# Two transformer blocks on one core: gate copies issued from ScalarE's queue, and three more places for gathered expert rows

**Profile.** How to read it: one execution, slowest core, us unless ns; L and a number is a source line. 1 busy time by engine, 2 the same in 40 slices (tenths; PEclk the granted TensorE clock), 3 DMA queues, 4 the chain that set the end, 5 groups by cost and what they waited for, 6 DMA issues and landing times.

```text
span 2135.3 us, 32826 instructions
## 1 busy us (share of the span) xinstructions
PE 2012.5 (94%) x13084; PEld 1841.6 (86%) x13084; DVE 1381.9 (65%) x2724; ACT 601.8 (28%) x1171; POOL 652.2 (31%) x631
## 2 busy tenths in 40 slices
PE   9999999599999998979999959999999899999999
PEld 9878899599999887868689959999988888777887
DVE  7467499577754545348839957775453646877885
ACT  3455411133200000026531113330000204765554
POOL 1000002699843433100100368984343320000000
PEclk9999999799999999989999989999999999999999
DMA  7546589899999999824457989999999993343565
GB/s 263 179 146 204 176 285 366 298 372 376 367 409 408 409 409 409 334 69 154 143 185 259 366 311 367 379 367 410 409 409 406 409 394 106 104 153 115 182 197 167
DMA packets 168951, 612.40 MB, mean 287 GB/s; under 512 B 19600, under 2 KB 19776, under 8 KB 168544
## 3 DMA queue, kind: packets, MB, share of 16 engines
q1 hardware_dynamic: 107712, 391.63, 50.4%
q0 software_dynamic: 60368, 217.38, 26.8%
q10 hardware_dynamic: 720, 1.31, 0.2%
HBM read 606.89 MB, written 1.05 MB: 285 GB/s over the span
## 4 chain that ended last, share of the span: by engine, by line
PE 47%; DMA 22%; DVE 9%; issue 2%; POOL 2%; ACT 1%; ACTq 0%; DVEq 0%
PE ps L985 15%; DMA plain<-in_peer_v 11%; DMA big<-in_peer_v,big 8%; PE ps L1016 8%; PE ps L689 4%; PE ps L772 3%; PE ps L725 2%; PE ps L728 2%; PE ps L692 2%; PE ps L732 2%; PE ps L972 2%; PE ps L761 2%; DMA big<-in_peer_ur,big 1%; DVE big L2341 1%; PE ps L824 1%
## 5 line engine op out<-in xcount | busy, mean ns | idle before, releaser
L1016 PE MATMUL ps<-big,plain 128*128 128x160 f32 x2752 | 406.1, 305 | 17.1 <-DMA plain<-in_peer_v 12.9
L1016 PEld LDWEIGHTS ps<-big,plain 128*128 128x128 f32 x2752 | 383.5, 193 | 39.1 <-DMA plain<-in_peer_v 20.9
L2514 DVE SCALAR_TENSOR_TENSOR big<-big 128x1024 f32<-128x1024 f32 x188 | 241.4, 1284 | 256.5 <-DMA big<-in_peer_v,big 255.8
L985 PE MATMUL ps<-big,plain 128*128 128x160 f32 x2496 | 358.4, 303 | 3.8 <-DMA plain<-in_peer_u 3.8
L985 PEld LDWEIGHTS ps<-big,plain 128*128 128x128 f32 x2496 | 346.8, 192 | 4.0 <-issue 4.0
L2094 DVE TENSOR_TENSOR lo<-raw,hi 128x1024 fp32r<-128x1024 f32 (+1 forms) x195 | 236.0, 1219 | 107.3 <-ACT hi L1495 106.8
L3196 POOL DMA_INDIRECT big<-in_peer_v,big x192 | 186.3, 970 | 325.0 <-DVE big L2514 296.2
L3196 POOL DMA_INDIRECT big<-in_peer_ur,big x192 | 222.3, 1158 | 171.4 <-DVE big L2508 111.1
L2508 DVE CUSTOM_DVE_ANT_0 big<-big 128x1024 f32<-128x1024 f32 x192 | 234.9, 1241 | 60.5 <-DMA big<-in_peer_ur,big 60.4
L1495 ACT ACTIVATE hi<-raw 128x1024 fp32r<-128x1024 f32 (+1 forms) x195 | 204.8, 1055 | 154.1 <-PE ps L732 53.3
L985 PE MATMUL ps<-big,plain_in_xs 128*128 128x160 f32 x1600 | 227.6, 300 | 0.0
(11 more groups left out here) (406 smaller groups left out, 2433.9 us busy)
## 6 DMA issues: line engine op xcount, KB each, us to landing
plain<-in_peer_v SPq DMA_DIRECT2D x172, 512.0 KB, 18.1
plain<-in_peer_u SPq DMA_DIRECT2D x156, 512.0 KB, 6.8
plain_in_xs<-in_peer_u SPq DMA_DIRECT2D x100, 512.0 KB, 7.1
plain_in_xs<-in_peer_v SPq DMA_DIRECT2D x84, 512.0 KB, 22.8
raw<-in_ret_vg SPq DMA_DIRECT2D x32, 512.0 KB, 4.1
raw<-in_peer_q SPq DMA_DIRECT2D x24, 512.0 KB, 3.5
raw<-in_ffn_up SPq DMA_DIRECT2D x22, 512.0 KB, 3.7
raw<-in_ffn_down SPq DMA_DIRECT2D x22, 512.0 KB, 3.4
```

The costliest lines, as they stand in the source:

```text
L985: ins = e.matmul(u.view[:, j * DENSE:(j + 1) * DENSE], w[:, k, :], Peer.xT[:, k, :], start=k == 0, stop=k == 7)
L1016: ins = e.matmul(us[b // 2].view[:, b % 2 * DENSE:(b % 2 + 1) * DENSE], w[:, b * 128:(b + 1) * 128], experts[:, k, :], start=k == 0 and b ...
L2514: e.scalar_tensor_tensor(out=sums, in0=rows, scalar=w, in1=sums, op0=ALU.mult, op1=ALU.add).then_inc(s_looked, 1)
```

**Timings so far.**

- median of 3 runs: 2133.24 us
- profiled execution, its own time: 2137.1 us
- its span, first to last instruction: 2135.3 us
- TensorE busy: 2012.5 us (94%)
- VectorE, GpSimd, ScalarE busy: 1381.9, 652.2, 601.8 us
- moved by DMA: 612.40 MB, mean 287 GB/s
- mean granted TensorE clock: 0.982
- expert part of layer 0, u pass / v pass: about 290 to 594 us / 594 to 912 us

**Computes.**

```python
q = (xc @ w_q).reshape(128, 8, 2, 128)
sc = einsum('thpd,hpnd->thpn', q, subkeys)
s1, i1 = top_k(sc[:, :, 0], 16); s2, i2 = top_k(sc[:, :, 1], 16)
cand = s1[..., :, None] + s2[..., None, :]
top, pos = top_k(cand, 16)
idx = take_along_axis(cidx, pos)          # 128 experts for each token
gate = softmax(top)                       # over 16 of each head
act = gelu(einsum('ted,td->te', u[idx], xc))
out = einsum('te,ted->td', gate * act, v[idx])
```

**Patch.** Three things are edited. (1) The six gate copies go from GpSimd's list to ScalarE's, after step c = 22; GpSimd's wait for list and gate copies goes from before gather 15 to before build 0, behind gathers up to 26; the four list copies go to behind gather 8. (2) Fetched rows get nine places, of which the last three are the three places of `raw`; `ROW_SLOTS` says which gather goes where, and from q = 126 on only the six in `big` are used. (3) Before SyncE's queue loads the next stage's first unit into `raw`, it waits until row 125 has been read (`looked(l, 126)`: 126 looks done).

```diff
-N_PLAIN, N_FIRST, N_ROWS, LATE = 10, 6, 6, 6
+N_PLAIN, N_FIRST, N_ROWS, IN_RAW, LATE = 10, 6, 9, 3, 6
+ROW_SLOTS = [q % 9 if q < 126 else (q - 126) % 6 for q in range(192)]
@@ peer_schedule
-            gathers += [q + N_ROWS] * len(steps[c, j])
+            gathers += [q + N_ROWS - (3 if i < 2 else 0) for i in steps[c, j]]
@@ rows_landed
-            m = 2 * LISTS * l + q
-            return s_row[m % N_ROWS], 16 * (m // N_ROWS + 1)
+            slot = ROW_SLOTS[q]
+            return s_row[slot], 16 * (l * ROW_SLOTS.count(slot) + ROW_SLOTS[:q + 1].count(slot))
@@ class Peer
-            rows = several(R, N_ROWS, UNIT)
+            rows = several(R, N_ROWS - IN_RAW, UNIT) + [raw[:, i, :] for i in range(IN_RAW)]
@@ act, peer
+                    if c == LISTED - 1:
+                        e.wait_ge(s_gate, 2 * l + 1)
+                        gate = Peer.sel[0][2].rearrange("p h k -> p (h k)")
+                        pairs_out(e, Peer.gate, gate, s_lgate)
+                        fourths_out(e, Peer.gate, gate, s_lgate)
@@ dve, look
-                    rows, i = Peer.rows[(2 * LISTS * l + q) % N_ROWS], q % LISTS
+                    rows, i = Peer.rows[ROW_SLOTS[q]], q % LISTS
@@ pool, look_up
-                m, i = 2 * LISTS * l + q, q % LISTS
-                if q >= N_ROWS:
-                    e.wait_ge(*looked(l, q - N_ROWS + 1))
-                e.indirect_dma_start(out=Peer.rows[m % N_ROWS], out_offset=None, in_=table,
+                slot, i = ROW_SLOTS[q], q % LISTS
+                if slot in ROW_SLOTS[:q]:
+                    e.wait_ge(*looked(l, max(n for n in range(q) if ROW_SLOTS[n] == slot) + 1))
+                e.indirect_dma_start(out=Peer.rows[slot], out_offset=None, in_=table,
...
@@ pool, beside_experts
                 e.wait_ge(s_list, 96 * l + 32)
-                early = N_ROWS + sum(len(LOOKS_AT[c, j]) for c in range(GATED) for j in range(2))
-                for q in range(early):
+                for q in range(N_ROWS):
                     look_up(l, q)
-                fourths_out(Peer.idx, Peer.listed, s_list)
-                e.wait_ge(s_gate, 2 * l + 1)
-                gate = Peer.sel[0][2].rearrange("p h k -> p (h k)")
-                pairs_out(Peer.gate, gate, s_lgate)
-                fourths_out(Peer.gate, gate, s_lgate)
-                e.wait_ge(s_list, 96 * (l + 1))
-                e.wait_ge(s_lgate, 96 * (l + 1))
-                q = early
+                fourths_out(e, Peer.idx, Peer.listed, s_list)
+                q = N_ROWS
                 for i in range(GROUPS):
                     while q < GATHERS[i]:
                         look_up(l, q)
                         q += 1
+                    if i == 0:
+                        e.wait_ge(s_list, 96 * (l + 1))
+                        e.wait_ge(s_lgate, 96 * (l + 1))
                     build(l, i)
@@ sp
                     if i in (215, 220, 225):
+                        if i == 215:
+                            e.wait_ge(*looked(l, 126))
                         n += 1
                         unit_load(n)
```

More of the change, by code:

```diff
@@ L446, in flat, with pairs_out, fourths_out @@
             return a.rearrange("p a t -> p (a t)")
+        def pairs_out(e, dst, src, done):
+            for s in range(2):
+                e.dma_start(dst[64 * s:64 * s + 64, 0:PAIRS], src[0:64, 64 * s:64 * s + 64]).then_inc(done, 16)
+        def fourths_out(e, dst, src, done):
+            for s in range(4):
+                e.dma_start(dst[32 * s:32 * s + 32, PAIRS:LISTS], src[64:LOOKED, 32 * s:32 * s + 32]).then_inc(done, 16)
         class Ret:
@@ L3192, in look_up @@
                 table = A[f"peer_ur{l}"] if q < LISTS else A[f"peer_v{l}"].rearrange("n p d -> (n p) d")
-                m, i = 2 * LISTS * l + q, q % LISTS
-                if q >= N_ROWS:
-                    e.wait_ge(*looked(l, q - N_ROWS + 1))
-                e.indirect_dma_start(out=Peer.rows[m % N_ROWS], out_offset=None, in_=table,
+                slot, i = ROW_SLOTS[q], q % LISTS
+                if slot in ROW_SLOTS[:q]:
+                    e.wait_ge(*looked(l, max(n for n in range(q) if ROW_SLOTS[n] == slot) + 1))
+                e.indirect_dma_start(out=Peer.rows[slot], out_offset=None, in_=table,
                                      in_offset=bass.IndirectOffsetOnAxis(ap=Peer.idx[:, i:i + 1], axis=0)
-                                     ).then_inc(s_row[m % N_ROWS], 16)
-            def pairs_out(dst, src, done):
-                for s in range(2):
-                    e.dma_start(dst[64 * s:64 * s + 64, 0:PAIRS], src[0:64, 64 * s:64 * s + 64]).then_inc(done, 16)
-            def fourths_out(dst, src, done):
-                for s in range(4):
-                    e.dma_start(dst[32 * s:32 * s + 32, PAIRS:LISTS], src[64:LOOKED, 32 * s:32 * s + 32]).then_inc(done, 16)
+                                     ).then_inc(s_row[slot], 16)
             def copies(l):
@@ L3234, in beside_experts @@
                 e.wait_ge(s_idx, l + 1)
-                pairs_out(Peer.idx, Peer.listed, s_list)
+                pairs_out(e, Peer.idx, Peer.listed, s_list)
                 e.wait_ge(s_list, 96 * l + 32)
-                early = N_ROWS + sum(len(LOOKS_AT[c, j]) for c in range(GATED) for j in range(2))
-                for q in range(early):
+                for q in range(N_ROWS):
                     look_up(l, q)
-                fourths_out(Peer.idx, Peer.listed, s_list)
-                e.wait_ge(s_gate, 2 * l + 1)
-                gate = Peer.sel[0][2].rearrange("p h k -> p (h k)")
-                pairs_out(Peer.gate, gate, s_lgate)
-                fourths_out(Peer.gate, gate, s_lgate)
-                e.wait_ge(s_list, 96 * (l + 1))
-                e.wait_ge(s_lgate, 96 * (l + 1))
-                q = early
+                fourths_out(e, Peer.idx, Peer.listed, s_list)
+                q = N_ROWS
                 for i in range(GROUPS):
```

**Outcome.** Run time went down by 1.3%.

The changed kernel takes 2105.98 us (median of 4 runs, 2103.07 to 2106.88). The kernel before, run on the same chip beside it, takes 2132.89 us (median of 4, 2131.4 to 2135.03). The ratio is 0.9871, 95% interval 0.9854 to 0.9888: 26.9 us faster, with an interval of about 24 to 31 us. The forecast was 2096 us, 37.5 us faster, range 2081 to 2114. The profiled execution took 2105.74 us with a span of 2104.0 us. Before, it was 2137.1 and 2135.3 us, which is 4.2 us above that kernel's median, so the two traces differ by 31.3 us where the medians differ by 26.9.

The account below looks back on a forecast made before the run. GpSimd's wait behind the gate copies was taken to bound the u passes, DMA the v pass. Gains of 19.6 us in layer 0 and 17.9 in layer 1, together 37.5, took the median 2133.2 to 2096 us, range 2081 to 2114.

Parts of the forecast that it names:

- the wait on GpSimd's queue held four engines: First spread of each u pass: GpSimd's wait for the copies delays rows and builds; TensorE waits 23.0 and 21.9 us.
- The upper bound that I gave for a pace of 2.9 us: Rows in the u pass 2.9 instead of 2.62 us apart: 8 us more in both layers, 2104 us.
- the rival that 7 us are lost there: GpSimd writes gathers 15 to 26 slowly, 1.98 us each; build 0 at 394.0, 7 us more a layer, 2110; chance 0.16.
- what should cost nothing: Places in `raw`, SyncE's wait for look 126, the switch to six places and copies on ScalarE: no time lost.
- The idle DMA time: Unused DMA time in the u passes, 34.8 and 31.7 us: up to some 32 us a layer can be kept.
- Gathers 9 to 26: Before the first spread: without the wait for copies, TensorE's wait shrinks to 3.7 us in layer 0, 3.4 in layer 1.
- the 3.7 us of waiting in the sum: Layer 0's first spread: TensorE arrives at 383.3 and waits for VectorE's build 0 until 387.0.
- the sum: Gains and losses of both layers added: 19.6 us in layer 0 and 17.9 in layer 1, together 37.5 us.
- What is late next: Spread 4: GpSimd's build 4, behind row 27, is done at 408.3, TensorE there at 405.0; 3.3 us charged each layer.
- I take it that waits of 3 to 4 us leave it full: TensorE's clock after the first spread stays full, so slow matmuls become fast: 2.3 us won in layer 0, 1.4 in layer 1.
- three more rows ahead: End of the u pass: three more rows fetched in idle DMA time, 1.3 us a layer, bounds nothing to 3.8 us.

Follow-up runs that it names:

- e3: Changed kernel with gathers 6 to 8 waiting for looks 0 to 2, so the first burst is six gathers, not nine: 2096.70 us, ratio 0.9839.
- the fastest kernel: Changed kernel with a first burst of six gathers and gathers only six ahead before all 40 builds, nine places kept: 2086.13 us, ratio 0.9792.

**Why the prediction was right, and why it promised 10 us too much.**

**Right: the wait on GpSimd's queue held four engines.** Both waits of the earlier trace rows are gone, and the runs with one half each show that it took both the places and the copies' new queue. Even the numbers of the chain hold: row 20 was read at 385.16 us (forecast 384.9), VectorE's build 0 ended at 386.70 + 0.68 = 387.4 (387.0), and look 27 started at 403.31 us (403.3). The pace of rows 19 to 27 was (403.31 - 382.60) / 8 = 2.59 us each, as I had chosen from the earlier trace rows (2.62), not 2.9. Look 17 itself began at 379.35 us and not at 377.06, behind the turned list that came late; its row had landed by then, and VectorE had to wait for row 19 again, so that nothing of this delay was left at row 20. That it hid there is luck. (The upper bound that I gave for a pace of 2.9 us was added up wrongly: a later first spread also brings TensorE later to the fifth, so it is some 6 us in both layers and 2102, not 8 and 2104. Nothing hung on it.) GpSimd's slow gathers did occur (1.67 to 1.97 us for six of the twelve) and build 0 on it ended at 387.1 us instead of 382.0, but this was still no later than VectorE's, so the rival that 7 us are lost there did not decide at this place.

**Right: what should cost nothing.** The places in `raw` and SyncE's wait for look 126, the change of places at q = 126, and the copies on ScalarE all cost nothing that the trace shows. The idle DMA time was a true measure of what can be kept: the v pass began earlier and did not take longer.

**Wrong: "Gathers 9 to 26" were costed, gathers 6 to 8 were not.** I had three more gathers go out at once and priced this at nothing, because they fill idle places. They stop TensorE for 3.5 us and lower its clock, so that the turn came 6.1 us late and the first spread at 389.22 us, instead of 387.0 at the end of a wait of 3.7 us. Most of the delay fell where I had TensorE wait anyway, so the 3.7 us of waiting in the sum became 0, and yet the spread was 2.2 us later than it said. The whole price, with the clock, is 6.1 us by the run with six ahead and the burst of nine against that without; e3's edit in the changed kernel brings 9.3.

**Near in size by luck, wrong in cause: "What is late next".** I charged 3.3 us in each layer because row 27 would be late. Measured are 0.82 + 0.36 + 3.32 = 4.5 us in layer 0 and 0.30 + 4.02 = 4.3 in layer 1. But row 27 was on time; GpSimd came late to build 4, after a list in which the four gathers ahead of build 2 alone took 5 us, and build 4 itself took 3.6 us and not 2.51 (its first instruction took 2.81 us beside two looks, where those of builds 0 to 3 took 0.8). And not all of it was new: from 290 to 600 us the kernel before had 4.9 us of such waits, which the sum had left out, against 7.3 now. I had costed GpSimd at one gather and one build, from the row that it waits for, and not its whole list from build 0 on. The run with three gathers fewer there took away 11.4 us, about what these waits and the slow matmuls around them come to in both layers (4.5 + 1.5 and 4.3 + 1.6).

**Wrong: "I take it that waits of 3 to 4 us leave it full".** After 3.32 us of idle time 32 matmuls took 5.67 us, and in layer 1 after 4.02 us 5.75, against 4.56: 1.1 and 1.2 us more. The granted clock was 0.83 in the window from 410 to 420 us and 0.79 from 320 to 330. The length of the wait alone does not tell it. With the first six, after 3.65 us the spread took 0.62 us, its length at the full clock, but the 32 matmuls behind it 6.24; and the 16 behind its first spread, after only 2.11 us, took 3.91 instead of 2.39. After the same 3.32 us as here, both spread and matmuls were fast with nine places only (0.62 and 4.56), and slower with the wait kept early (1.01 and 7.13). In the fastest kernel 2.89 us at the first spread were followed by 3.94 for 16. So a wait of 2 to 4 us cost up to 3 us more by the clock, or nothing, and the sum should have had that as a range.

**Near enough: "three more rows ahead".** 1.3 us a layer was taken; the v passes were 2.1 and 0.6 us shorter, and with rows alone changed the net was 0.4 and 1.3.

The account for layer 0, then: the v pass was to begin 19.6 - 1.3 = 18.3 us earlier and began 15.9 earlier. The first spread was 2.2 us later than forecast; waits and slow matmuls around the fifth were 4.5 + 1.1 + 0.4 (its own 1.01 against 0.62 us) in place of 3.3, which is 2.7 more; together 4.9. What came back is 2.5, of which 2.1 is that the later spreads waited 2.8 us instead of the 4.9 of before; 0.4 I can't assign. In layer 1 it is 16.6 forecast against 12.6. Besides, I took the profiled execution's gain over to the median whole. It was 31.3 us by the traces, 6.2 short of the forecast; the other 4.4 are that the traced execution before stood 4.2 above its median, and the one after 0.2 below.

**What to carry to other kernels.**

Look for the wait, not for the issue: a short transfer that costs nothing in bytes can hold a whole queue when the instruction that waits for it stands ahead of work that doesn't need it. When such a wait is taken away, write down the whole list of the engine that stood in it, from the first released instruction to the last that the bottleneck waits for: that engine is the next to be late, and work fetched ahead in its list is paid there. More room for transfers is not a reason to issue them all at once: here the same nine places were worth 20 us more with six rows in flight in the first burst and six ahead among the builds.

**What the hardware showed that I had not expected.**

**TensorE stops, without a wait, under a burst of nine gathers.** The stop begins 8.2 to 8.8 us after the first of nine gathers (here, in layer 0, at 322.72, the gather at 314.41 us), and it comes in both layers and in all six kernels that issue nine in a row; with six it is 0.4 us at most. In the same 6 us (322 to 328) the gathers' queue, q0, took 87.0% of DMA, and SyncE's plain loads, q1, 14.2%. The DMA view of the changed kernel:

```profile
DMA packets 685, 2.48 MB, mean 414 GB/s; under 512 B 82, under 2 KB 82, under 8 KB 684
...
q0 software_dynamic: 585, 2.13, 87.0%
q1 hardware_dynamic: 99, 0.34, 14.2%
q8 instruction: 1, 0.02, 1.0%
```

and that of the kernel before:

```profile
q0 software_dynamic: 342, 1.26, 52.5%
q1 hardware_dynamic: 316, 1.16, 48.2%
```

But in the fastest kernel, which doesn't stop, q0 has 78.9% and q1 22.2% in the same 6 us, so the share alone does not say it. Most of its idle times fall in the middle of units, where the code has no wait, and the profile names no releaser; in the kernel with six ahead and the burst of nine all three do (27 + 2 + 2 matmuls). What TensorE lacked there was not tried and stays open. One candidate is its next instructions: the view has a queue of kind "instruction", q8, with one packet in this stretch in each of the three kernels, so the packets do not tell a kernel that stops from one that doesn't. That the burst causes it is shown; how, is not.

**A build on GpSimd is not of one length.** Its instructions took 0.8 us by the median between 396 and 414 us, and one took 2.81 beside two looks of VectorE without a pause between them (407.64 to 410.0 us). The Trainium skill (SBUF — State Buffer, SBUF: two separate sides) says that an instruction of VectorE with two inputs in SBUF and one of GpSimd that reads SBUF lock each other out: the one that starts first holds the shared ports for its whole length. A look has two inputs in SBUF and a build reads SBUF; the build's instruction started 0.14 us after the first look, and its 2.0 us too many are less than the two looks' 2.4, so the trace agrees. Gathers were slowed beside looks as well, from 0.94 to as much as 1.97 us, one look's time and no more; whether by the same lock is not shown.
